# Two transformer blocks in float32 on one core: the activation buffers begin 204 bytes later in each partition

**Profile.** The page is one execution under the profiler, slowest core; times in us unless marked ns, Lnnn a source line. Parts: engine busy times, 40 slices in busy tenths (PEclk is TensorE's granted clock), DMA queues, the critical chain, the costliest instruction groups (busy, mean ns, idle before and its releaser), DMA issues.

```text
span 2902.9 us, 49417 instructions
## 1 busy us (share of the span) xinstructions
PE 2885.3 (99%) x19658; PEld 2415.3 (83%) x19658; DVE 1570.4 (54%) x2227; ACT 1109.4 (38%) x1689; POOL 1585.3 (55%) x1912
## 2 busy tenths in 40 slices
PE   9999999999999999999999999999999999999998
PEld 7877777788888888888888898888898888988887
DVE  5467888424556666775434274435763441473635
ACT  4454445333443332443433243333433342342323
POOL 6432233355546666577544556565584444565654
PEclk9999999999999999999999999999999999999999
DMA  4211111233326687433222223232333222232232
GB/s 173 95 46 42 43 55 54 98 138 102 125 85 226 234 280 261 165 124 123 86 87 72 94 88 111 90 106 87 111 126 109 79 89 84 88 102 95 95 102 73
DMA packets 92292, 322.21 MB, mean 111 GB/s; under 512 B 10144, under 2 KB 14368, under 8 KB 91808
## 3 DMA queue, kind: packets, MB, share of 16 engines
q1 hardware_dynamic: 84544, 302.39, 31.6%
q10 hardware_dynamic: 7520, 16.67, 1.7%
HBM read 315.09 MB, written 3.93 MB: 110 GB/s over the span
## 4 chain that ended last, share of the span: by engine, by line
PE 98%; issue 1%; POOL 1%; DVE 1%; DMA 0%; ACT 0%; POOLq 0%; SPq 0%; ACTq 0%; DVEq 0%
PE bank L906 25%; PE bank L910 25%; PE bank L907 25%; PE bank L1254 2%; PE bank L899 2%; PE bank L901 2%; PE bank L900 2%; PE bank L1265 2%; PE bank L1273 1%; PE bank L934 1%; PE bank L936 1%; PE bank L935 1%; PE bank L958 1%; PE bank L960 1%; PE bank L1786 1%
## 5 line engine op out<-in xcount | busy, mean ns | idle before, releaser
L837 POOL TENSOR_TENSOR w_lo<-w_raw,w_hi 128x256 fp32r<-128x256 f32 x1736 | 1420.4, 853 | 984.7 <-ACT w_hi L1863 974.0
L906 PE MATMUL bank<-act,w_hi 128*128 128x512 f32 (+1 forms) x3464 | 1312.1, 379 | 4.2 <-POOL w_lo L837 1.9
L910 PE MATMUL bank<-act,w_lo 128*128 128x512 f32 (+1 forms) x3464 | 1292.0, 373 | 0.0
L907 PE MATMUL bank<-act,w_hi 128*128 128x512 f32 (+1 forms) x3464 | 1290.9, 373 | 0.0
L906 PEld LDWEIGHTS bank<-act,w_hi 128*128 128x128 f32 x3464 | 652.4, 188 | 127.0 <-issue 8.9
L910 PEld LDWEIGHTS bank<-act,w_lo 128*128 128x128 f32 x3464 | 652.2, 188 | 115.5
L907 PEld LDWEIGHTS bank<-act,w_hi 128*128 128x128 f32 x3464 | 652.9, 188 | 106.2
L1863 ACT CAST w_hi<-w_raw 128x1024 fp32r<-128x1024 f32 (+1 forms) x438 | 454.1, 1043 | 338.0 <-DMA w_raw<-in_weights 156.2
L1871 ACT ACTIVATE arena<-bank 128x512 f32<-128x512 f32 (+1 forms) x177 | 104.1, 592 | 416.9 <-PE bank L910 400.3
L855 POOL TENSOR_TENSOR stats<-stats,exponent 128x8 f32<-128x8 f32 (+2 forms) x38 | 46.6, 1226 | 296.6 <-DVE stats L2918 150.2
L2604 DVE TENSOR_TENSOR act<-tmp,act 128x512 fp32r<-128x512 f32 (+1 forms) x140 | 122.2, 873 | 77.2 <-ACT act L1890 72.7
(11 more groups left out here) (362 smaller groups left out, 3067.7 us busy)
## 6 DMA issues: line engine op xcount, KB each, us to landing
w_raw<-in_weights SPq DMA_DIRECT2D x471, 512.0 KB, 3.5
arena<-in_ada SPq DMA_DIRECT2D x96, 512.0 KB, 4.7
arena<-in_strips ACTq DMA_DIRECT2D x8, 448.0 KB, 3.6
arena<-in_x ACTq DMA_DIRECT2D x1, 2048.0 KB, 11.0
y_scratch<-tmp ACTq DMA_DIRECT2D x7, 256.0 KB, 2.0
arena<-y_scratch ACTq DMA_DIRECT2D x1, 1792.0 KB, 7.9
arena<-in_dft ACTq DMA_DIRECT2D x2, 777.5 KB, 4.3
arena<-in_x SPq DMA_DIRECT2D x3, 512.0 KB, 7.3
```

Of the source, the lines that this page charges most:

```text
L837: ins = nc.gpsimd.tensor_tensor(w_lo[:, k, cols], weights_of(u)[:, cols], w_hi[:, k, cols].bitcast(F32), ALU.subtract)
L906: nc.tensor.matmul(o, wh, xh, start=first, stop=False)
L907: nc.tensor.matmul(o, wh, xl, start=False, stop=False)
L910: mm = nc.tensor.matmul(o, wl, xh, start=False, stop=last)
```

**Starting point.**

- median of 2 runs: 2904.92 us (2904.67 to 2905.17)
- span of the profiled execution: 2902.9 us, 49417 instructions
- TensorE matmuls (PE): 2885.3 us busy, 99% of the span, x19658
- TensorE weight loads (PEld): 2415.3 us, 83%, x19658
- VectorE (DVE): 1570.4 us, 54%
- ScalarE (ACT): 1109.4 us, 38%
- GpSimd (POOL): 1585.3 us, 55%
- mean granted TensorE clock: 0.999
- DMA: 322.21 MB, mean 111 GB/s
- PE's share of the chain that ended last: 98%

**Reference program.**

```python
proj = (n @ w_in[l]).astype(f32)
...
h = h + (merged @ w_out[l].astype(f32)).astype(h.dtype)
h = h + memory_cross_attention(rmsnorm(h, norm_x_g[l]), rmsnorm(mem, norm_mem_g[l]),
                               xa_wq[l], xa_wkv[l], xa_wo[l])
u = rmsnorm(h, norm_ffn_g[l]) @ ffn_w1[l]
h = h + (jnp.square(jax.nn.relu(u)) @ ffn_w2[l]).astype(h.dtype)
...
x = x + g1 * token_mix(h, w_in[l], w_fourier[l], w_ret[l], w_out[l])
h = rmsnorm_2(x, norm2_g[l]) * (1.0 + sc2) + sh2
x = x + g2 * conv_ffn(h, ffn_up[l], conv_w[l], conv_b[l], ffn_down[l])
```

**Change tried.** Two buffers that nothing reads or writes are allocated: one of 51 words ahead of the activation buffers, one of 13 words behind them. The three activation buffers (and `arena2` and `relu`, which lie over them) begin 204 bytes later, at 332 modulo 512. All that is allocated behind them begins 256 bytes later: `params` at 384, `table` at 396, `tmp`, `squares` and `square_sum` at 156, `arena` at 124. The three weight buffers stay at 128.

```diff
@@ -304,12 +304,14 @@
         w_lo = sb("w_lo", [P, RING, UNIT], F32R)
 
 
+        sb("ahead_of_acts", [P, 51])
         with nc.sbuf_tensor("arena2", [P, 2 * KT * S], F32) as arena2:
             pass
         acts = {"A2": sb("act2", [P, 2, KT, S], F32R), "A1": sb("act1", [P, 2, KT, S], F32R)}
         with nc.sbuf_tensor("relu", [P, 2, S], F32) as RELU:
             pass
         acts["YA"] = sb("act_attn", [P, 2, 2, S], F32R)
+        sb("behind_acts", [P, 13])
         params = sb("params", [P, PTOTAL])
         table = sb("table", [P, TTOTAL])
         tmp = sb("tmp", [P, 2, S])
```

**Outcome.** New time over old: 1.018, so slower.

The changed kernel takes 2957.09 us (2 runs, 2957.0 to 2957.18) against 2904.92 us: ratio 1.018, with a 95% interval of 1.015 to 1.0209. It is slower, by 52 us; at 2% the verdict stays open. The granted TensorE clock is 0.999 in both profiles, so the clock plays no part. The prediction was 2863 us, with a range up to 2930.

The account below looks back on a forecast made before the run. The prediction took TensorE to bound the kernel, through the time from one dense matmul to the next. Its terms were 2904.9 - 43 (dense, folded and attention matmuls) + 1.5 (Fourier product) = 2863 us, range 2780 to 2930.

Parts of the forecast that it names:

- What bounds the kernel: TensorE almost everywhere: the dense products' three matmul lines carry 75% of the chain that ended last; other engines have slack.
- The direction: Faster: 4 ns off each of 10,870 dense, folded and attention matmuls once operands leave equal addresses, 43 us in all.
- natural trial: Fourier product: L960, streaming from 380 over weights at 128, shows 278 ns; L936, both at 128, shows 283 ns.
- The low end of the range: 2780 us, if most of the 13 ns that a dense 512-column matmul takes beyond 213.3 ns were gone.
- The places: Modulo 512: weights stay at 128, activations go from 128 to 332, the arena from 380 to 124.
- The rival that came true: Dense matmuls: new distance costs 5 ns each, from L1786's 396 ns against L907's 389; 2959 us, no chance of its own.
- The small term: Fourier product, L958 to L960: 384 matmuls streaming from 124, close to weights at 128, give back 4 ns each, 1.5 us.

**Why the prediction was wrong.**

- **What bounds the kernel: right.** It said that the change could act only through the time from one dense matmul to the next, on TensorE, and that the other engines had slack. After the change TensorE holds 97% of the chain that ended last (98% before), and the growth of its matmuls accounts for 51.8 us of the 52.1 us by which the span grew.
- **The direction: wrong, and this is the step that failed.** The prediction took 4 ns off every dense matmul "as what leaving equal addresses gives". It read that from one natural trial in the trace before: a line of the Fourier product (L960), whose moving operand stands at another place against the weights, showed 278 ns where others of its width showed 283. Those matmuls have 256 or 258 columns; most of the dense ones have 512. It was also the lowest of three lines; the other two showed:

```profile
L958 PE MATMUL bank<-arena_r,w_hi 128*128 128x258 f32 x64 | 18.2, 285 | 0.0
L959 PE MATMUL bank<-arena_r,w_hi 128*128 128x258 f32 x64 | 17.9, 279 | 0.0
```

  The main cause of the measured 52 us is that a dense 512-column matmul starts its follower after 233.3 ns instead of 227.0, because the moving operand no longer stands a multiple of 256 bytes from the weights. With the weights moved by the same 224 bytes the kernel took 2906.78 us; with the activations 256 bytes from the weights 2905.42 us; with them 192 or 32 bytes away 2954.19 and 2955.84 us. With only the buffers behind the activations moved it took 2905.16 us. At 256 columns the same move gave a gain, as the trial had shown: 119.7 to 118.3 ns. The sign depends on the width, and 9,240 matmuls of 512 columns (3 x 2,920 and 3 x 160) outweigh 1,632 of 256. The low end of the range, 2780 us, counted on most of the 13 ns by which a dense 512-column matmul's 226.7 ns exceed 512 columns at 2.4 GHz; in no run did these matmuls follow each other in under 226.9 ns on average.
- **The places: wrong by a rounding.** The prediction put the activations at 332 modulo 512 bytes and the moving operand of the natural trial at 380. The compiled kernels have 352 and 332: each buffer's start is rounded up to a multiple of 32 bytes, and the spectrum does not begin where the arena does. This did not make the error of sign: with the data really at 332 the kernel took 2937.41 us, still 32 us slower, although its 256-column matmuls went down to 117.2 ns.
- **The rival that came true: right in sign and size, in good part by luck.** The prediction named one strong way to come out slower: a cost of 5 ns on each dense matmul, 2959 us. Measured were 6.3 ns and 2957.09 us, and the range, which ended at 2930 us, left this out. The rival rested on one row, a retention matmul (L1786) at 396 ns where the dense ones showed 389. That row had the right width, 512 columns, but it is a poor trial of the distance: its own two operands stand 224 bytes apart modulo 256, while the weights loaded as it streams lie in the same buffer as its moving operand, a multiple of 256 bytes away. And the same matmuls took 397, 392 and 390 ns in three kernels in which all of these stood at the same places: with only the buffers behind the activations moved, in the changed kernel, and with the weights moved too.
- **The small term: not seen.** The prediction gave back 4 ns on each of the 384 matmuls of the Fourier product, 1.5 us in all, since their operand came close to the weights' place. At 256 columns L960 showed 280 ns before and 278 after, at 258 columns 278 and 280.

On the mechanism: while one matmul streams its moving operand, the next one's weights are being loaded, as the changed kernel's timeline shows (start us, us):

```profile
1169.89 0.40 PE L909 MATMUL bank<-act,w_hi 128*128 128x512 f32 x1
1169.89 0.19 PEld L912 LDWEIGHTS bank<-act,w_lo 128*128 128x128 f32 x1
1170.12 0.40 PE L912 MATMUL bank<-act,w_lo 128*128 128x512 f32 x1
```

In these runs it was the places of the two operands against each other that changed the spacing of the dense matmuls, not the place of either alone. High and low weights stand alike in every kernel, modulo 512, so the runs do not tell apart the weights already in use and those being loaded. The Trainium skill, page "TensorE: Matmul & The Clock Gate", section "Step-by-step: what each phase is for", has two independent read ports for the two operands and says that "Loading the next tile's weights doesn't steal SBUF read bandwidth from the running matmul". Read strictly, the places of the two should then not matter. These runs show 6.3 ns per 512-column matmul between distances of 0 and 224 bytes, with the same instructions, and here the measurement decides: the places matter. That the two reads get in each other's way in the memory is one reading of it. No run took the weight loads away, and it explains neither the gain at 256 columns nor the retention matmuls of L1771, which took 394 ns before with their moving operand and the weights loaded meanwhile a multiple of 256 bytes apart. So it is argued and not shown.

**What to carry to other kernels.**

Where 512-column matmuls run back to back and each loads its weights, try the moving operand's buffer and the weights' buffer a multiple of 256 bytes apart. In this kernel 0 and 256 bytes were the fast ones for the dense products; its 256-column matmuls were faster at the other distances, by 1.4 to 3.3 ns, so the width that carries the time decides. Read the places from the compiled program, not from a sum of sizes. A change of address is worth a run even if it does no work: 32 bytes here cost 1.7%. Take a natural trial only from instructions of the same shape as those that carry the time, look at all of its rows and not at the best one, and when two rows disagree in sign, let the range cover both.

**What the runs showed of the hardware.**

- The spacing of the 512-column matmuls of the dense products was 227 ns at distances of 0 and 256 bytes between the two operands, and 233 ns at 32, 192 and 224. At 256 columns it was the other way round: 119.8 ns at 0 and 256, 116.5 to 118.3 ns at the others.
- The spacing takes a few values. At distance 0 it was 226 or 227 ns for most L910 (2,582 of 2,936); at 224 bytes mostly 231, 232 or 235 ns; at 204 bytes each of the three lines had a value of its own (L906 mostly 231, L907 228, L910 234). The distance is the same for the three, so it does not set the spacing by itself.
- A VectorE line was faster where TensorE was slower: the one on `arena` and `params` in the gated feed-forward. Groups by shape, in the changed kernel:

```profile
L3594 DVE TENSOR_SCALAR arena<-arena,params 128x512 f32<-128x512 f32 x88 | 50.3, 572 | 188.2 <-ACT arena L1873 187.9
```

  and with only the buffers behind moved:

```profile
L3593 DVE TENSOR_SCALAR arena<-arena,params 128x512 f32<-128x512 f32 x88 | 52.9, 601 | 172.3 <-ACT arena L1872 171.9
```

  Its operands have the same places in these two kernels. It took 601 or 602 ns in the four kernels with distance 0 or 256, and 571 to 579 ns in the four others. Not all of VectorE's lines go that way: that on `square_sum` and `squares` took 864 ns in the changed kernel and 840 with only the buffers behind moved. What links these times to TensorE's was not tested, and VectorE holds 1% of the chain that ended last.
